# Depthwise taps chained over blocks half a block apart in a two-layer trunk step on one core

### What is the reference?

```python
def conv_mixer(x, past_u, w_pw1, b_pw1, w_dw, b_dw, ln_g, ln_b, w_pw2, b_pw2):
    a, g = jnp.split(_dense(x, w_pw1) + b_pw1, 2, axis=-1)     # 2048 -> 2 x 2048
    u = a * jax.nn.sigmoid(g)
    u_full = jnp.concatenate([past_u.astype(u.dtype), u], axis=1)
    y = lax.conv_general_dilated(                              # depthwise, 31 taps
        u_full, w_dw[:, None, :], window_strides=(1,), padding='VALID',
        dimension_numbers=('NWC', 'WIO', 'NWC'), feature_group_count=D_MODEL) + b_dw
    y = jax.nn.silu(layer_norm(y, ln_g, ln_b))
    out = _dense(y, w_pw2) + b_pw2                             # 2048 -> 2048
    return out, u_full[:, -CONV_STATE:]
```

### What does the change do?

The first projection goes block by block from its second group: each half group reads weights for one block (four units of four 128-row slices, 512 bytes wide in each piece), and its banks are freed singly. VectorE's taps are ordered in blocks that interleave the second half of one block's chain with the first half of the next one's, with the gate of a later block ten taps ahead of the end. TensorE does 10 and 12 taps of the last two blocks where it did 18 and 14, and the last block's taps on VectorE go into two accumulators. The inverse root of the layer norm comes from one ScalarE function in the place of a square root and a VectorE reciprocal, four matmuls on constants follow the sums, and the fronts of the pairs are issued two pairs ahead. The copies of the new cache rows move three units later.

```diff
     POST_K = [3, 5, 7, 9]
     ROOTS = [0, 2, 3, 4, 6, 7, 9, 10, 12, 13]
     LN_VAR = 3
-    INVERSES = [None, 1, 2, None, 3, None, 4, None, 5]
+    INVERSES = [None, 1, None, None, 2, None, 3, None, 4]
     M_STEPS = 10
-    PE_TAPS = [18, 14]
-    LATE = 8
+    PE_TAPS = [10, 12]
+    GLU_AT = 10
...
+        def glu_read(c):
+            return (banks_read if c % 2 else even_glu), c // 2 + 1
...
+        def taps_of(c):
+            return W - (PE_TAPS[c - (C - 2)] if c >= C - 2 else 0)
+        def taps_ahead(c):
+            return taps_of(c) if c == C - 2 else (taps_of(c) + 1) // 2 if c < C - 2 else 0
+        def tap_block(c):
+            rest = [(c, j) for j in range(taps_ahead(c), taps_of(c))] if c >= 0 else []
+            ahead = [(c + 1, j) for j in range(taps_ahead(c + 1))] if c + 1 < C else []
+            both = min(len(rest), len(ahead))
+            order = [tap for two in zip(rest, ahead) for tap in two] + rest[both:] + ahead[both:]
+            return order
+        tap_no = {}
+        for c_ in range(-1, C):
+            for tap in tap_block(c_):
+                tap_no[tap] = len(tap_no) + 2
         def conv_done(c):
-            return (c // 2) * (2 * W) + (2 * W + 1 if c % 2 else 2 * W + 1 - LATE)
-        def tap_order():
-            pairs = [(j, i) for j in range(W - LATE) for i in range(2)]
-            return pairs + [(j, i) for i in range(2) for j in range(W - LATE, W)]
+            return tap_no[(c, taps_of(c) - 1)]
...
-        def tail_weights(j, slot):
+        def chunk_weights(g, j, slot):
             quads = raw[:, slot, :, :].rearrange("p k (r n) -> p (k r) n", r=2)
             w = conv_w_pw1[0].rearrange("(k p) n -> p k n", p=P)[:, 4 * (j % 4):4 * (j % 4) + 4, :]
-            col = (C - 2 + j // 4) * P
-            yield quads[:, :, 0:P], w[:, :, col:col + P]
-            yield quads[:, :, P:2 * P], w[:, :, D + col:D + col + P]
+            yield quads[:, :, 0:P], w[:, :, bass.ds(g * (2 * P) + j // 4 * P, P)]
+            yield quads[:, :, P:2 * P], w[:, :, bass.ds(g * (2 * P) + (D + j // 4 * P), P)]
...
-                for dst, src in (tail_weights(j, slot) if isinstance(g, str) else weight_dmas(p, g, j, slot)):
+                by_chunk = p is ph["pw1"] and not isinstance(g, int)
+                for dst, src in (chunk_weights(g, j, slot) if by_chunk else weight_dmas(p, g, j, slot)):
...
+            def glu(c):
+                act.wait_ge(*glu_read(c - 2))
+                act.wait_ge(units_used, c * 4 + 4)
+                s.activation(tB[:, c % 2, :], PS[:, bank_of(c // 2) + 2 * (c % 2) + 1, 0:T], ACT.Sigmoid,
+                             bias=vec("b_pw1", C + c)).then_inc(glu_sig, 1)
             def lay_window(c):
+                act.wait_ge(*glu_read(c))
...
+            def conv_square(c):
+                act.wait_ge(conv_step, conv_done(c))
+                if c >= 2:
+                    act.wait_ge(conv_sum, 2 * c)
+                s.activation(sq[:, 0, c % 2, :], branch[:, c, :], ACT.Square).then_inc(conv_sq, 1)
...
+            p = ph["pw2"]
+            glu_first()
+            lay_window(0)
+            lay_window(1)
+            for c in range(2, C):
+                glu(c)
+                lay_window(c)
+                if c == C - 1:
+                    for j in range(2):
+                        split(p, 0, j, p.unit0 + j)
+                conv_square(c - 2)
+                if c == C - 6:
                     lay_diags()
-            p = ph["pw2"]
-            glu_one(0)
-            act.wait_ge(tail_u, 1)
-            lay_window(C - 2)
-            for j in range(2):
-                split(p, 0, j, p.unit0 + j)
-            glu_one(1)
-            act.wait_ge(banks_read, first.groups)
-            lay_window(C - 1)
             for b in range(B):
                 s.activation(u_new[:, :, b * L:(b + 1) * L], u_smp[:, :, b, TAIL:TAIL + L], ACT.Copy)
             s.activation(u_new[:, :, TS:TS + TAIL], u_prm[:, :, TP:TP + TAIL], ACT.Copy).then_inc(u_packed, 1)
-            conv_squares(first.groups - 2)
-            s.activation(warm[:, 0:1], eps[:, 0:1], ACT.Sqrt)
+            s.activation(warm[:, 0:1], eps[:, 0:1], ACT.Abs_reciprocal_sqrt)
...
-            s.activation(root[:, :], root[:, :], ACT.Sqrt, bias=eps[:, 1:2]).then_inc(stat_root, 1)
+            s.activation(rp[:, :], root[:, :], ACT.Abs_reciprocal_sqrt, bias=eps[:, 1:2]).then_inc(stat_root, 1)
...
+            def glu_out(c):
                 dve.wait_ge(glu_sig, c + 1)
-                dve.wait_ge(units_used, UNSPLIT - 4 * (1 - i))
-                a = PS[:, BANKS + 2 * i, 0:T]
+                a = tA[:, c, :] if c < 2 else PS[:, bank_of(c // 2) + 2 * (c % 2), 0:T]
+                if c >= 2:
+                    dve.wait_ge(units_used, c * 4 + 4)
+                gate = tB[:, c % 2, :]
                 v.scalar_tensor_tensor(out=u_prm[:, c, TAIL:TAIL + TP], in0=a[:, 0:TP], scalar=vec("b_pw1", c),
-                                       in1=tB[:, i, 0:TP], op0=ALU.add, op1=ALU.mult)
-                last = v.scalar_tensor_tensor(
+                                       in1=gate[:, 0:TP], op0=ALU.add, op1=ALU.mult)
+                v.scalar_tensor_tensor(
+            def conv_tap(c, j):
+                chains = 2 if c == C - 1 else 1
+                out = acc[:, :] if j % chains else branch[:, c, :]
+                u = u_win[:, c % WSLOTS, j * LANES:j * LANES + T]
                 if j == 0:
                     dve.wait_ge(u_laid, c + 1)
+                    v.tensor_scalar(out, u, vec("w_dw", c), vec("b_dw", c), ALU.mult, ALU.add).then_inc(conv_step, 1)
+                elif j < chains:
+                    v.tensor_scalar(out, u, vec("w_dw", c + j * C), None, ALU.mult).then_inc(conv_step, 1)
                 else:
+                    dve.wait_ge(conv_step, tap_no[(c, j - chains)])
                     v.scalar_tensor_tensor(out=out, in0=u, scalar=vec("w_dw", c + j * C), in1=out, op0=ALU.mult,
+                                           op1=ALU.add).then_inc(conv_step, 1)
+            def conv_block(c):
+                order = tap_block(c)
+                for n, (chunk, j) in enumerate(order):
+                    if 0 <= c < C - 2 and n == len(order) - GLU_AT:
+                        glu_out(c + 2)
+                    conv_tap(chunk, j)
+            def tail_join():
+                c = C - 2
+                dve.wait_ge(tail_mm, 1)
+                dve.wait_ge(conv_step, conv_done(c))
+                v.tensor_tensor(branch[:, c, :], branch[:, c, :], PS[:, 0, 0:T], ALU.add).then_inc(tail_out, 1)
+            def last_join():
+                c = C - 1
+                dve.wait_ge(conv_step, conv_done(c))
+                v.tensor_tensor(branch[:, c, :], branch[:, c, :], acc[:, :], ALU.add).then_inc(tail_step, 1)
+                dve.wait_ge(tail_mm, 2)
+                dve.wait_ge(tail_step, 1)
+                v.tensor_tensor(branch[:, c, :], branch[:, c, :], PS[:, 1, 0:T], ALU.add).then_inc(tail_out, 1)
...
-                    if j:
+                    if j >= 2:
...
             dve.wait_ge(cache_ready, C // 2)
-            for w in range(1, p.groups):
-                conv_group(w - 1)
-            conv_tail()
+            glu_in_part(0, 0)
+            for c in range(2):
+                glu_out(c)
+            for c in range(-1, C - 2):
+                conv_block(c)
+            conv_block(C - 2)
+            tail_join()
+            conv_block(C - 1)
+            last_join()
             done[0] = None
             p = ph["pw2"]
             split(p, 0, 0, p.unit0)
+            split(p, 0, 1, p.unit0 + 1)
             dve.wait_ge(mean_sum, 1)
             v.tensor_scalar(tA[:, 0, :], PS[:, 2, 0:T], 1.0 / D, None, ALU.mult).then_inc(ln_step, 1)
             dve.wait_ge(stat_sum, 2)
             v.scalar_tensor_tensor(out=root[:, :], in0=PS[:, 3, 0:T], scalar=1.0 / D, in1=tA[:, 1, :],
                                    op0=ALU.mult, op1=ALU.subtract).then_inc(ln_step, LN_VAR - 1)
             less_mean(0)
-            inverse(2, rp)
-            before = preps("pw2", then=[lambda: clear_acc()])
-            before[0] = [lambda: prep_front_part("pw2", 0), lambda: split(p, 0, 1, p.unit0 + 1),
-                         lambda: prep_front_part("pw2", 1), lambda: prep_back_part("pw2", 0),
-                         lambda: split(p, 0, 2, p.unit0 + 2)]
+            less_mean(1)
+            dve.wait_ge(stat_root, ROOTS[2])
+            before = {0: [lambda: prep_front_part("pw2", 0), lambda: prep_front_part("pw2", 1), lambda: prep_front_part("pw2", 2),
+                          lambda: prep_back_part("pw2", 0), lambda: split(p, 0, 2, p.unit0 + 2)]}
+            for j in range(1, C // 2):
+                before[j] = [lambda j=j: prep_front_part("pw2", j + 2)] if j + 2 < C // 2 else []
+                before[j].append(lambda j=j: prep_back_part("pw2", j))
+            before[C // 2] = [lambda: clear_acc()]
             window(p, 0, split, before)
```

(147 more changed lines are left out.)

### Where does the old version spend its time?

One profiled execution on the slowest core, in us unless ns is written; L12 is line 12 of the kernel. 1 busy time (PEld: TensorE's weight loads), 2 busy tenths in 40 slices (PEclk: granted clock), 3 DMA queues, 4 the chain that ended last, 5 costly groups with the idle time before them and its releaser, 6 DMA issues.

```text
span 2979.0 us, 49169 instructions
## 1 busy us (share of the span) xinstructions
PE 2917.0 (98%) x18572; PEld 2759.1 (93%) x18572; DVE 1552.6 (52%) x2013; ACT 1078.2 (36%) x1270; POOL 79.3 (3%) x117
## 2 busy tenths in 40 slices
PE   8999799999999999999999999999999999999998
PEld 5777699999999999999788889999999999999997
DVE  2999846544433344444765554547444433444444
ACT  3224444333333333333433333435333333333333
POOL 3111000000000000000000000000000000000000
PEclk9999999999999999999999999999999999999999
DMA  6433244444444444444244554443444444444442
GB/s 181 126 121 120 85 143 131 146 150 150 150 149 148 148 149 147 153 150 141 89 149 131 155 172 145 134 154 121 156 148 149 151 150 150 148 148 148 150 150 95
DMA packets 374565, 423.32 MB, mean 142 GB/s; under 512 B 27034, under 2 KB 302210, under 8 KB 374114
## 3 DMA queue, kind: packets, MB, share of 16 engines
q1 hardware_dynamic: 367776, 399.61, 42.3%
q0 software_dynamic: 5744, 22.21, 2.4%
q10 hardware_dynamic: 960, 0.38, 0.1%
HBM read 409.22 MB, written 14.31 MB: 142 GB/s over the span
## 4 chain that ended last, share of the span: by engine, by line
PE 92%; DVE 5%; issue 1%; ACT 1%; DMA 0%; ACTq 0%; DVEq 0%
PE PS L1521 27%; PE PS L1522 26%; PE PS L1523 26%; PE PS L1519 8%; DVE branch L1075 1%; PE PS L1560 1%; DVE branch L1103 1%; DVE lo L945 1%; PE PS L1803 1%; DVE C L1449 0%; PE PS L1796 0%; ACT sq L733 0%; DVE branch L1156 0%; DVE x L1159 0%; PE PS L1821 0%
## 5 line engine op out<-in xcount | busy, mean ns | idle before, releaser
L945 DVE TENSOR_TENSOR lo<-raw,hi 128x1024 fp32r<-128x1024 f32 x688 | 841.7, 1225 | 1135.2 <-ACT hi L574 1134.8
L1521 PE MATMUL PS<-xh,hi 128*128 128x320 f32 x4096 | 1277.8, 312 | 28.3 <-issue 14.3
L1523 PE MATMUL PS<-xh,lo 128*128 128x320 f32 x4096 | 1270.5, 310 | 0.0
L1522 PE MATMUL PS<-xl,hi 128*128 128x320 f32 x4096 | 1270.3, 310 | 0.0
L574 ACT ACTIVATE hi<-raw 128x1024 fp32r<-128x1024 f32 x688 | 724.8, 1057 | 1162.2 <-PE PS L1523 1158.9
L1521 PEld LDWEIGHTS PS<-xh,hi 128*128 128x128 f32 x4096 | 772.1, 189 | 45.9 <-issue 30.2
L1522 PEld LDWEIGHTS PS<-xl,hi 128*128 128x128 f32 x4096 | 772.1, 189 | 0.0
L1523 PEld LDWEIGHTS PS<-xh,lo 128*128 128x128 f32 x4096 | 771.6, 188 | 0.0
L1523 PE MATMUL PS<-hh,lo 128*128 128x320 f32 x1408 | 435.8, 310 | 0.0
L1522 PE MATMUL PS<-hl,hi 128*128 128x320 f32 x1408 | 435.8, 310 | 0.0
L1521 PE MATMUL PS<-hh,hi 128*128 128x320 f32 x1408 | 435.7, 309 | 0.0
(11 more groups left out here) (291 smaller groups left out, 1317.2 us busy)
## 6 DMA issues: line engine op xcount, KB each, us to landing
raw<-in_ffn_w_gate SPq DMA_DIRECT2D x352, 256.0 KB, 2.8
raw<-in_ffn_w_up SPq DMA_DIRECT2D x352, 256.0 KB, 3.0
raw<-in_ffn_w_down SPq DMA_DIRECT2D x352, 256.0 KB, 3.2
raw<-in_conv_w_pw SPq DMA_DIRECT2D x192, 256.0 KB, 2.9
raw<-in_mlstm_w_v SPq DMA_DIRECT2D x64, 256.0 KB, 3.3
raw<-in_mlstm_w_out SPq DMA_DIRECT2D x64, 256.0 KB, 3.2
raw<-in_mlstm_w_q SPq DMA_DIRECT2D x64, 128.0 KB, 2.3
raw<-in_mlstm_w_k SPq DMA_DIRECT2D x64, 128.0 KB, 2.7
```

The lines of the kernel that those rows point to most:

```text
L945: v.tensor_tensor(lo[:, slot, :, :], raw[:, slot, :, :], hi[:, slot, :, :].bitcast(F32), ALU.subtract).then_inc(lo_done, 1)
L1521: mm(out, hi[:, slot, kk, cols], rhs_hi[:, k, :], start=begin, stop=False, skip_group_check=True)
L1522: mm(out, hi[:, slot, kk, cols], rhs_lo[:, k, :], start=False, stop=False, skip_group_check=True)
L1523: ins = mm(out, lo[:, slot, kk, cols], rhs_hi[:, k, :], start=False, stop=end, skip_group_check=True)
```

### What were the times without the change?

| what | before |
|---|---|
| median of 3 runs | 2980.19 us (2978.99 to 2982.47) |
| the profiled execution's own span | 2979.0 us |
| busy over the span: TensorE / VectorE / ScalarE | 98% / 52% / 36% |
| L668, laying out the prompt part of a window | x16, 2432 ns each |
| L654, a sigmoid | x12, 527 ns each |
| L1075, a tap of a pair of blocks | x420, 557 ns each |
| mean DMA rate over the span | 142 GB/s |

### What happened to the run time?

Faster: a run takes 0.57% less time than it did.

The kernel after takes 2964.16 us (median of 4 runs, 2962.03 to 2964.86) against 2980.11 us before (2978.99 to 2982.47): ratio 0.9943, 95% interval 0.9931 to 0.9955, or 16 us less. The profiled execution spans 2962.6 us; TensorE stays at 98% of it, VectorE at 52%.

A forecast was written before the change was run, and what follows sets the result against it. TensorE's gapless first projection, VectorE's taps trailing it, then normalisation and unit spacing were taken to set the end. Gains of 9.5, 1.5 to 2 and 4 us were summed to 15 us, giving 2965 us, range 2955 to 2975.

The forecast's parts named there:

- fewer taps behind TensorE's end: End of the first projection: VectorE's work after TensorE's end falls from 27.5 us to 18.0, 9.5 us gained.
- a shorter normalisation: Between last join and second projection: reciprocal goes, a mean subtraction is added, a weight split moves; 1.5 to 2 us gained.
- units of the second projection closer together: First group of the second projection: TensorE's units start 4.4 us apart instead of 5.02, 4 us gained over the group.
- VectorE would catch up with TensorE: First projection: a block costs VectorE 15.6 us, less than TensorE's 17.3, so the rest after TensorE's end is fixed.
- two chains throughout: VectorE's taps in the first projection: always two chains interleaved, 0.478 us a tap against 0.585 in one chain.
- The fixed remainder behind TensorE: VectorE after the first projection's last matmul: sigmoid and gate 1.8, taps 5.4 and 9.1, joins 0.5 and 1.2; together 18.0 us.
- The dropped reciprocal: Normalisation ahead of the second projection: VectorE's reciprocal of 2.15 us goes.
- The second mean subtraction ahead: Normalisation ahead of the second projection: one more mean subtraction, costing 0.8 us, stands in the reciprocal's place.
- The moved weight split: Normalisation ahead of the second projection: a weight split moves; no size of its own was given.
- Pairs two ahead: First group of the second projection: fronts prepared two pairs ahead take the chain from pair to pair apart; 4 us gained.
- the reuse of weight slots: First group of the second projection: the limit left once the pair chain is apart, reckoned at 4.4 us per unit.
- The other side: Groups from the second on: 512-byte weight pieces starve TensorE, 10% on six groups, 21 us, time 2986; held unlikely, slower 0.05.

### Why was the prediction right?

The forecast was 2965 us by 15 us of gain in three places: fewer taps behind TensorE's end, a shorter normalisation, and units of the second projection closer together. Measured were 2964.2 us and 16 us less. The gain came in these three places, and each gave a little more than it was sized. That the total is within 1 us is partly luck: the three came to 2.4 us more, and 1.2 us were lost in stages that the change does not touch.

**Main cause: fewer taps are open when TensorE ends.** From TensorE's last matmul of the first projection to the last join it took 27.5 us before and 17.1 us after (305.33 to 322.42). Behind the last gate 42 taps were left, at 24.0/42 = 0.57 us each, in one dependent chain after another; now 29 are left, at 14.2/29 = 0.49. VectorE in the kernel before (the last 16 taps and the joins follow):

```profile
270.65 0.48 DVE L1052 SCALAR_TENSOR_TENSOR u_prm<-PS,vcol,tB 128x256 f32<-128x256 f32 x1 [0.28 <-ACT tB L654]
...
307.57 0.48 DVE L1086 SCALAR_TENSOR_TENSOR u_prm<-PS,vcol,tB 128x256 f32<-128x256 f32 x1
...
308.15 6.88 DVE L1075 SCALAR_TENSOR_TENSOR branch<-u_win,vcol,branch 128x320 f32<-128x320 f32 x12
...
315.43 7.01 DVE L1103 SCALAR_TENSOR_TENSOR branch<-u_win,vcol,branch 128x320 f32<-128x320 f32 x12
```

Thirteen taps fewer are 7.4 us, cheaper ones 2.4, the gate comes 1.2 us sooner behind TensorE's end (2.05 to 0.81), the joins take 0.6 more: 10.4. By this count it is fewer open taps first, and cheaper ones second. With this part alone, what acts behind the join put back, the kernel took 2968.2 us against 2981.0, ratio 0.9961 (0.9949 to 0.9974).

The prediction said that VectorE would catch up with TensorE. It does, but up to its last pair it was not behind in the kernel before either: there too it waited for each pair's sigmoid, 0.28 us at 270.65. What changed is how much the order leaves behind that point. A pair is gated only when TensorE has done both of its blocks, so behind the gates at 271 and 272 us 108 taps were to do while TensorE needed 34.6 us more. Now the first of these two blocks is gated by itself at 254.30, and behind the gate of the second, at 271.53, 96 taps are left, although TensorE does ten taps fewer. The last block's two accumulators belong to this too: its 19 taps took 8.6 us, by estimate 11.1 at the 0.585 us of one chain; no run takes them away alone.

**Neither half of it works by itself.** The prediction put the gain down to two chains throughout. With the new block order but the taps of the two chains one after the other a block cost VectorE 19.4 us against TensorE's 17.2, the join came 39 us later and the kernel took 2999.8 us. With all taps of a pair alternating in the old order of pairs they cost 0.50 us on average as in the new kernel (0.525 before), yet the kernel took 3 us more than before (ratio 1.0011, 1.0002 to 1.0021): the two blocks of a pair end together, and VectorE waits 3.1 us per pair for a window that could not be laid sooner. The half-block offset takes this wait away, because one chain is always half way when the other ends: once it has caught up, VectorE in the new kernel waits for the sigmoid alone, 1.05 us a block. The prediction did not see that part.

**The fixed remainder behind TensorE** was forecast at 18.0 us from its pieces and measured at 17.1: sigmoid and gate 1.4 (1.8 forecast), ten taps 5.6 (5.4), join 0.4 (0.5), nineteen taps 8.6 (9.1), two joins 1.1 (1.2). A block cost VectorE 16.1 us, not the forecast 15.6, since a tap took 0.50 us on average and not 0.478; with TensorE at 17.2 us a block that cost nothing.

**From the join to the second projection's first matmul** the forecast was 1.5 to 2 us; it was 2.5 (12.0 to 9.5). The dropped reciprocal gave 2.2, all on the chain: with it put back the first matmul came 11.7 us behind the join. The second mean subtraction ahead took 0.7 us beside the reciprocal (11.0 us to the first matmul with one subtraction, 11.7 with two) and 0.3 without it (9.2 and 9.5), where 0.8 was forecast. What the forecast left out is 0.9 us: the last block is joined by itself, TensorE has summed the one before it by then, and the mean starts 2.2 us behind the join instead of 3.1. The moved weight split, which it mentioned unpriced, now stands ahead of the mean:

```profile
322.34 2.35 DVE L943 TENSOR_TENSOR lo<-raw,hi 128x1024 fp32r<-128x1024 f32 x2
...
322.48 0.81 PE L1526 MATMUL PS<-branch,ones 128*128 128x320 f32 x2 [1.00 <-DVE branch L1092]
...
324.61 0.48 DVE L1215 TENSOR_SCALAR tA<-PS 128x320 f32<-128x320 f32 x1
```

TensorE's sum for the mean is through at 323.29, and VectorE is at the two splits until the mean starts. With one split ahead, as before, the mean could start about 1.2 us sooner; that is an estimate, and no run tried it.

**Pairs two ahead** were forecast at 4 us, with units 4.4 us apart by the reuse of weight slots; the forecast gave no working for the 4.4. The trace has 8.59 and 8.30 us for two units, each second one waiting, and 4.5 us less from the first matmul to the next layer. With pairs one ahead units stand 5.02 us apart again and the stretch takes 4.1 us more. The limit moved from the chain of a pair (SiLU, high part, low part, subtraction, scaling) to the reuse of slots, as forecast, and not to TensorE's own 3.5 us a unit (24 records 0.147 us apart). Ahead of TensorE's wait at 342.02, which ends on a pair's low part (xl):

```profile
337.32 1.06 ACT L591 ACTIVATE hi<-raw 128x1024 fp32r<-128x1024 f32 x1 [2.06 <-PE PS L1489]
...
338.41 1.23 DVE L943 TENSOR_TENSOR lo<-raw,hi 128x1024 fp32r<-128x1024 f32 x1 [1.75 <-ACT hi L591]
...
341.15 0.82 DVE L1148 TENSOR_TENSOR xl<-sq,xh 128x640 fp32r<-128x640 f32 x1
```

ScalarE's split of the next weights waits 2.06 us until TensorE has freed a slot, VectorE's low part of them waits for it, and the pair stands behind both.

**The other side**, TensorE starved by weights in 512-byte pieces, did not come: it took 0.269 to 0.270 us a matmul record, in the last group before and in all seven after.

The three stages make 17.4 us where the forecast had 15, and TensorE's end 0.2 more; 1.2 of these 17.6 us are missing at the end of the profiled run. They are lost in stages that the change does not touch, whose time differed by up to 4.9 us between the profiled executions; no cause of it was shown.

The same instruction with a recorded 0.55 us comes every 0.467 us when two chains alternate and every 0.585 us when each tap depends on the last. The Trainium skill's page "VectorE: DVE Perf Modes" says under "The DRAIN you can't avoid" that the next operation does not start until the pipe is empty, and adds that a next operation that is not held starts earlier. The first clause alone would make the order of taps worth nothing; the trace agrees with the addition, 0.467 us from one tap to the next against 0.55 recorded for one.

### What carries over to other kernels?

Where a chain of dependent VectorE operations runs in the shadow of TensorE, let a second chain alternate with it, half a chain apart, so that buffers and results come free evenly; alternating in lockstep gave the saving back in a wait for buffers. What matters at the end of such a stage is how many operations are still open when the leading engine stops, and that is read from the trailing engine's timeline behind the other's last instruction. When a chain is shortened, look for the next limit in the same rows before sizing the gain: here the reuse of slots left 4.1 us of gain, where units at TensorE's own 3.5 us instead of 5.0 would by estimate have given 7 x 1.5 = 10.5.

### What did the runs show of the hardware?

- A VectorE operation on 128x320 fp32 elements with a recorded duration of 0.55 us costs 0.467 us behind an independent one and 0.585 us behind one whose result it reads.
- The same operation got dearer while GpSimd added 128x320 elements to its running sums: with the chains one after the other four taps beside two such additions took 3.28 us, 0.82 each, and 25 taps with none beside them took 14.64 us, 0.586 each. No run takes the additions away.
- Matmuls on constants that filled part of an idle gap (6.4 us of idle time down to 4.2) did not save the clock: it fell to 1.2 GHz 1 us after the work began instead of before it, and the slow stretch lasted 3.4 us in both cases. Even that 1 us is not safe: with the chains one after the other, the same matmuls and again 4.2 us of idle time, the clock stood at the lower level (0.51) from the first matmul on, for 3.4 us. With the reciprocal put back (6.4 us idle) the slow stretch lasted 5.9 us, from 334.5 to 340.4, so its length differs between runs.
